# Three scalings of normalised chunks move between the evacuations of the transposes

## The chip, the cores and the metric

The kernel runs on the eight cores of one Trainium2 chip, each core on its own part of the input. The time of a run is device microseconds of the slowest core. Besides the times there is one profiled execution, whose trace gives every instruction of the slowest core (and, on demand, of the others) with its start, its duration and what it waited for. In the text, TensorE (PE in the rows) does matrix products and transposes, VectorE (DVE) and ScalarE (ACT) element-wise work, GpSimd (POOL) casts and issues loads, and SyncE (SP) issues the other transfers.

## The reference, cut to what matters

One layer of a hybrid decoder over x of shape (4, 2048, 2048), with 16 learned tokens ahead of each sequence. The normalised input is projected to five groups of columns. Half of the mixer is a gated linear recurrence; the other half, which the change touches, is a convolution module:

```python
def conformer_conv(u, dw_w, dw_b, ln_w, ln_b, pw_w, pw_b):
    v = u[..., :D_CONF] * jax.nn.sigmoid(u[..., D_CONF:])
    v = causal_depthwise_conv(v, dw_w, dw_b)
    v = jax.nn.silu(layer_norm(v, ln_w, ln_b))
    return v @ pw_w + pw_b
# layer_norm: (x - mu) * rsqrt(var + eps) * w + b, mu and var over the 1024 channels
# y = concat(y_lru * silu(g_lru), conformer * silu(g_conf)) @ w_out
# out = x + rms_norm(y)
```

## The kernel before

Each core computes 1024 of its own positions (and, for the recurrence, the 1040 ahead of them). Every engine runs its own program, written out by hand, in that program's order; the engines are tied together by counting semaphores.

The stretch around the change lies between the projections and the output product, at about 411 to 492 us. The convolution's result lies in the tile C: 64 groups of 16 channels, in a layout whose partitions are 8 phases of the position by 16 channels. It is handled in eight chunks of eight groups each (chunk a is groups 8a to 8a+7, 128 x 1024 numbers). For each chunk:

- VectorE subtracts the mean (`centre(a)`, line 1148) and multiplies by the reciprocal deviation (`norm(a)`, line 1155, here called the scaling; it raises the count `v_cn`).
- ScalarE waits for `v_cn`, and applies weight, bias and swish, eight instructions per chunk (`silu_s(a)`, line 824, into SP_, named sprime in the rows). After each chunk it takes one gate from PSUM (`silu_gc`, line 806).
- TensorE waits for the swish and transposes the chunk's eight groups into one PSUM bank (`turn_tokens(a)`, line 551).
- VectorE copies that bank to the tile TT (`evac_t1(a)`, line 1174, raises `v_t1`).
- TensorE waits for `v_t1` and transposes back with the channels on the partitions (`turn_channels(a)`, line 563).
- VectorE copies that to the tile ST (`evac_t2(a)`, line 1179).

TensorE interleaves these transposes with the last projection, that of the gate (line 339 with the tile hnt, sixteen pieces m of 16 matmuls each; 2m and 2m+1 share weights). `turn_tokens(a)` stands behind piece a + 7 and `turn_channels(a)` behind piece a + 8, so the order is: piece 7, tokens 0, piece 8, tokens 1, channels 0, piece 9, tokens 2, channels 1, and so on:

```python
                if 7 <= m < 15:
                    turn_tokens(m - 7)
                if m >= 8:
                    turn_channels(m - 8)
```

`turn_tokens(a)` from a = 2 on also waits for copy a - 2 (`v_t1` at a - 1), and `turn_channels(a)` from a = 2 on for `v_t2` at a - 1. `turn_channels(0)` also waits for the last gates of the recurrence (`a_r` and `a_i` at 40), which ScalarE computes ahead of its first swish.

After the transposes TensorE runs the pointwise projection (line 604, sixteen groups of eight matmuls; groups 4 to 7 wait for ScalarE's last four gates, groups 8 to 15 for VectorE's results of eight groups before) and the output product (line 613). VectorE closes the recurrence's last block (line 1040 and the scans of lines 1045 and 1060, which need ScalarE's square roots of line 765, then line 1067), and evacuates the pointwise projection (line 1197). GpSimd issues the loads of w_out (line 1243) when pieces of the projection or transposes are over and so their buffers are free; SyncE issues the load of the post-norm weights (line 1367) behind these and behind the scan's state (line 1054).

Of the kernel before, what the change touches and what calls it, by code (L numbers as in the profile page):

```python
# [137 lines left out]
def build_program():  # L138
# [39 lines left out]
    with stack:  # L178
# [676 lines left out]
        def _(e):  # L855
# [180 lines left out]
            def inject(own, j):  # L1036
                i, x = (IO, XO) if own else (IP, XP)
                e.wait_ge(S.a_m, 2 * j + (2 if own else 1))
                e.wait_ge(S.v_i, chain_n(own, j, 1 if own else 2))
                e.tensor_tensor(out=i, in0=i, in1=x, op=ALU.mult).then_inc(S.v_u, 1)  # L1040
# [103 lines left out]
            def centre(a):  # L1144
                if a == 0:
                    e.wait_ge(S.a_c2, 16)
                cc = C[:, 8 * a:8 * a + 8, :]
                e.tensor_tensor(out=cc, in0=cc, in1=MU.unsqueeze(1).broadcast_to([128, 8, 128]),  # L1148
                                op=ALU.subtract).then_inc(S.v_sub, 1)

            def norm(a):
                e.wait_ge(S.a_rstd, 1)
                e.wait_ge(S.v_sub, a + 1)
                cc = C[:, 8 * a:8 * a + 8, :]
                e.tensor_tensor(out=cc, in0=cc, in1=RSTD.unsqueeze(1).broadcast_to([128, 8, 128]),  # L1155
                                op=ALU.mult).then_inc(S.v_cn, 1)
# [7 lines left out]
            for a in range(4):  # L1164
                norm(a)
                centre(4 + a)
            for a in range(4, 8):
                norm(a)

            def evac_t1(a):  # L1170
                e.wait_ge(S.t_t1, a + 1)
                if a >= 2:
                    e.wait_ge(S.t_t2, a - 1)
                e.tensor_copy(out=TT[a % 2].rearrange("n q g c -> n g q c"),
                              in_=PST[6 + a % 2].rearrange("n g (q c) -> n g q c", q=NQ)).then_inc(S.v_t1, 1)

            def evac_t2(a):
                e.wait_ge(S.t_t2, a + 1)
                e.tensor_copy(out=ST[:, a, :, :], in_=PST[3 + a % 2]).then_inc(S.v_t2, 1)

            for a in range(8):
                evac_t1(a)
                if a > 0:
                    evac_t2(a - 1)
            evac_t2(7)
            inject(False, 7)
            scan_p(7)
# [281 lines left out]
```

## Time and profile before

| | |
|---|---|
| time, median of 3 runs | 611.79 us (611.58 to 612.38) |
| profiled execution, its own time | 612.12 us |
| its span, slowest core (core 0) | 610.6 us |
| spans of the eight cores | 605.3 to 610.6 us |
| TensorE busy | 575.5 us, 94% of the span |
| VectorE, ScalarE, GpSimd busy | 339.9, 295.5, 85.7 us |

The time is a little longer than the span, which runs from the first to the last instruction of the slowest core. Busy shares are means over stages with different limits, and matrix products are pipelined, so a TensorE that is 94% busy has not much idle time but may run at a lower clock; the granted clock is given as a share of full speed.

### The profile page before, as it was taken

Reading aid. Unit: us, or ns where it says so; the run is one execution under the profiler, and the core shown is the slowest. Engines: PE = TensorE matmul, PEld = TensorE weight load, DVE = VectorE, ACT = ScalarE, POOL = GpSimd, SP = SyncE. Lnnn points to the kernel's source line nnn. Section 1 sums busy time; section 2 is a strip of 40 time slices with the busy share of each in tenths; the row PEclk is TensorE's granted clock in tenths of the full one; section 3 lists DMA queues with packets and bytes.
Section 4 is the critical chain, followed back from the end, with each engine's and each line's share of the span. In section 5 each row is a group of like instructions: output and inputs, shape, how many; then the busy total and the mean of one; then the engine's idle time right before and its main releaser. Section 6 shows DMA issues by size and latency. Waiting matters only on the chain.

```text
span 610.6 us, 10940 instructions; the slowest of 8 cores (605.3 to 610.6 us)
## 1 busy us (share of the span) xinstructions
PE 575.5 (94%) x3816; PEld 319.8 (52%) x3872; DVE 339.9 (56%) x500; ACT 295.5 (48%) x450; POOL 85.7 (14%) x129
## 2 busy tenths in 40 slices
PE   4579999999999999999999999999799999999994
PEld 1568855555455555555555555554455444444442
DVE  4255546551124586878787787839435715344443
ACT  2449466651124657576757667528992004221211
POOL 1002000000102141322313140622120000000000
PEclk9979999999999999999999999999899999999998
DMA  7998999954899464444444453399995403334442
GB/s 177 221 239 241 220 226 236 235 120 89 154 170 166 79 105 78 86 77 78 79 79 78 79 87 70 60 161 168 168 173 116 191 1 138 137 139 137 164 175 77
DMA packets 30407, 83.57 MB, mean 137 GB/s; under 512 B 11249, under 2 KB 11377, under 8 KB 26993
## 3 DMA queue, kind: packets, MB, share of 16 engines
q0 software_dynamic: 11952, 43.52, 42.5%
q1 hardware_dynamic: 18402, 39.34, 20.8%
q8 instruction: 33, 0.54, 0.4%
q14 instruction: 20, 0.16, 0.1%
HBM read 115.82 MB, written 10.55 MB: 207 GB/s over the span
## 4 chain that ended last, share of the span: by engine, by line
PE 86%; DMA 5%; DVE 4%; issue 3%; ACT 1%; DVEq 0%; SPq 0%; ACTq 0%
PE ps L339 50%; PE ps L613 18%; DMA xs<-xo 5%; PE ps L604 4%; PE ps L467 4%; PE ps L494 3%; PE ps L330 2%; DVE c L1148 1%; PE ps L477 1%; PE ps L481 1%; PE ps L563 1%; DVE c L1155 1%; PE ps L551 0%; DVE hnb L892 0%; DVE ip L1045 0%
## 5 line engine op out<-in xcount | busy, mean ns | idle before, releaser
L339 PE MATMUL ps<-hnt,win 128*128 128x512 bf16 (+3 forms) x1456 | 262.1, 335 | 10.8 <-ACT hnt L652 3.9
L339 PEld LDWEIGHTS ps<-hnt,win 128*128 128x128 bf16 x1488 | 130.2, 100 | 122.2 <-issue 11.3
L848 ACT ACTIVATE jk<-ps 128x512 bf16<-128x512 f32 x32 | 19.1, 597 | 109.6 <-PE ps L613 109.3
L339 PE MATMUL ps<-hntp,win 128*128 128x346 bf16 (+2 forms) x576 | 66.0, 266 | 1.2 <-issue 1.1
L613 PE MATMUL ps<-wout,yl 128*128 128x512 bf16 x251 | 59.6, 379 | 0.3
L613 PE MATMUL ps<-wout,yc 128*128 128x512 bf16 x251 | 59.4, 379 | 0.3
L339 PEld LDWEIGHTS ps<-hntp,win 128*128 128x128 bf16 x576 | 42.8, 97 | 21.9 <-issue 1.4
L1208 DVE TENSOR_TENSOR outt<-ps,npost 128x512 f32<-128x512 f32 x32 | 22.0, 690 | 45.5 <-ACT jk L848 45.0
L1240 POOL DMA_DIRECT2D win<-w_in_r x36 | 19.2, 535 | 192.0 <-PE ps L339 113.3
L643 ACT ACTIVATE jk<-xs 128x2048 bf16<-128x2048 f32 (+1 forms) x17 | 32.4, 1906 | 25.2 <-DMA xs<-xo 20.5
L892 DVE SCALAR_TENSOR_TENSOR hnb<-xs,vecs,npre 128x2048 bf16<-128x2048 f32 (+1 forms) x17 | 40.0, 2351 | 1.8
L613 PEld LDWEIGHTS ps<-wout,yc 128*128 128x128 bf16 x256 | 25.1, 98 | 30.2
L613 PEld LDWEIGHTS ps<-wout,yl 128*128 128x128 bf16 x256 | 25.0, 98 | 30.2
L1248 POOL CAST xcbp<-xmp 128x346 bf16<-128x346 f32 (+1 forms) x24 | 30.9, 1288 | 24.3 <-DVE xmp L1025 24.2
L905 DVE SCALAR_TENSOR_TENSOR v<-ps,vecs,sg 128x512 bf16<-128x512 f32 x16 | 11.9, 749 | 35.7 <-PE ps L339 33.9
L467 PE MATMUL ps<-xl,dg__59 128*128 128x346 bf16 (+2 forms) x153 | 30.4, 336 | 0.4
L777 ACT ACTIVATE csq<-c 128x512 f32<-128x512 f32 x16 | 10.1, 630 | 38.7 <-DVE c L1091 38.7
L742 ACT ACTIVATE rp<-ps,vecs 128x346 f32<-128x346 f32 (+1 forms) x24 | 13.2, 549 | 30.5 <-DVE vecs L1054 16.6
L339 PE MATMUL ps<-hnt,wine 128*128 128x512 bf16 x124 | 27.4, 379 | 0.2
L604 PE MATMUL ps<-st,pw 128*128 128x512 bf16 x125 | 27.5, 379 | 0.2
L824 ACT ACTIVATE sprime<-c,vecs 128x128 bf16<-128x128 f32 x64 | 25.5, 498 | 2.2 <-DVE c L1155 2.2
L330 PE MATMUL ps<-ident,hnb 128*128 128x128 bf16 (+1 forms) x272 | 19.6, 230 | 6.3 <-DVE hnb L892 5.8
(128 smaller groups left out, 696.8 us busy)
## 6 DMA issues: line engine op xcount, KB each, us to landing
win<-w_in_r POOLq DMA_DIRECT2D x36, 512.0 KB, 8.6
dg<-taps POOLq DMA_DIRECT2D x16, 640.0 KB, 7.7
xs<-xo SPq DMA_DIRECT2D x8, 1024.0 KB, 12.8
xs<-xp SPq DMA_DIRECT2D x8, 1024.0 KB, 15.8
wout<-w_out POOLq DMA_DIRECT2D x16, 512.0 KB, 12.5
xe<-xo SPq DMA_DIRECT2D x8, 1024.0 KB, 5.3
out<-outt SPq DMA_DIRECT2D x32, 256.0 KB, 2.1
vd<-v SPq DMA_DIRECT2D x8, 264.0 KB, 10.1
```

Of the source, the lines that this page charges most:

```text
L330: ins = e.transpose(out=PST[TB + k // 8][:, k % 8, 0:n], in_=HNB[i % 3][0:n, k * 128:(k + 1) * 128], identity=ident[0:n, 0:n])
L339: ins = e.matmul(out, lhsT=WIN[win_slot(q)][:, k, :], rhs=rhs(k), start=(k == 0), stop=(k == KT - 1))
L467: ins = e.matmul(b[:, 0:n], lhsT=dg4[:, j * 4 + k, :], rhs=XL[j % 2][:, o + k:o + k + n], start=(k == 0), stop=(k == 3))
L604: ins = e.matmul(PSB[PW_BANK[m % 8]], lhsT=PW[ci][:, co * 128:(co + 1) * 128], rhs=ST[:, ci, 4 * hh:4 * hh + 4, :].rearrange("p a b -> p ( ...
L613: return e.matmul(PSB[(i % 2) * 4 + dsl], lhsT=y[:, cc % 8, i * 128:(i + 1) * 128], rhs=WOUT[cc][:, dsl * 512:(dsl + 1) * 512], start=(cc ...
L643: e.activation(out=JK[0:n, :], in_=XS[i % 4][0:n, :], func=AF.Square, accum_out=SQ[i]).then_inc(S.a_sq, 1)
L824: e.activation(out=SP_[:, g, :], in_=C[:, g, :], func=AF.Silu, bias=vcol("lnbP", g), scale=vcol("lnwP", g)).then_inc(S.a_s, 1)
L848: e.activation(out=JK2, in_=PSB[(i % 2) * 4 + dsl], func=AF.Square, accum_out=OSQ[i][:, dsl:dsl + 1]).then_inc(S.a_osq, 1)
L892: e.scalar_tensor_tensor(out=HNB[i % 3][0:n, :], in0=XS[i % 4][0:n, :], scalar=RS[i], in1=NPRE[0:n, :], op0=ALU.mult, op1=ALU.mult).then_i ...
L1208: e.tensor_tensor(out=OUTT[i % 2][:, sl], in0=PSB[(i % 2) * 4 + dsl], in1=NPOST[:, sl], op=ALU.mult).then_inc(S.v_on, 1)
L1240: e.dma_start(out=WIN[win_slot(q)], in_=win_d[WIN_COL[q]]).then_inc(d_win[win_slot(q)], 16)
L1248: e.tensor_copy(out=(XCBO if own else XCBP)[:, t0:t0 + n], in_=(XO if own else XP)[:, t0:t0 + n]).then_inc(S.p_xcb, 1)
```

## The change

The scalings of chunks 5, 6 and 7 leave the place ahead of the copies and stand one by one behind the copies: chunk 5 behind `evac_t1(0)`, chunk 6 behind `evac_t1(1)` and `evac_t2(0)`, chunk 7 behind `evac_t1(2)` and `evac_t2(1)`. The scaling of chunk 4 stays where it was. Nothing else is changed, on VectorE or elsewhere.

```diff
             for a in range(4):
                 norm(a)
                 centre(4 + a)
-            for a in range(4, 8):
-                norm(a)
+            norm(4)
...
                 evac_t1(a)
                 if a > 0:
                     evac_t2(a - 1)
+                if a < 3:
+                    norm(5 + a)
             evac_t2(7)
             inject(False, 7)
             scan_p(7)
```

## Rows read from the trace of the kernel before

**Rows 1.** The cores: span and mean granted TensorE clock of each.

```profile
core 0: 610.6 us, clock 0.988
...
core 3: 609.2 us, clock 0.994
```

**Rows 2.** The waits, 405 to 500 us: total us, times, longest us.

```profile
PE ps L563 <- DVE tt L1174: 3.4, 1, 3.4
...
ACT sprime L824 <- DVE c L1155: 2.2, 1, 2.2
```

**Rows 3.** The chain that ended last, 424 to 464 us: start, us, what.

```profile
428.11 3.49 DVE c L1155 x3
431.60 0.61 DVE tt L1174
432.21 0.35 issue
```

**Rows 4.** The same chain, 490 to 612 us, where TensorE's part ends.

```profile
594.12 8.60 PE ps L613 x39
602.72 0.02 issue
```

**Rows 5.** TensorE's timeline: start, us, line, operation, [idle before <- releaser].

```profile
424.69 0.61 PE L551 MATMUL ps<-ident,sprime 128*128 128x128 bf16 x8
...
428.59 0.61 PE L551 MATMUL ps<-ident,sprime 128*128 128x128 bf16 x8
432.56 1.01 PE L563 MATMUL ps<-ident,tt 128*128 128x128 bf16 x8 [3.36 <-DVE tt L1174]
...
437.88 0.61 PE L551 MATMUL ps<-ident,sprime 128*128 128x128 bf16 x8
438.33 0.61 PE L563 MATMUL ps<-ident,tt 128*128 128x128 bf16 x8
...
442.23 0.61 PE L551 MATMUL ps<-ident,sprime 128*128 128x128 bf16 x8
...
464.62 27.57 PE L604 MATMUL ps<-st,pw 128*128 128x512 bf16 x125
```

**Rows 6.** VectorE's timeline, from the last scalings on.

```profile
426.98 4.62 DVE L1155 TENSOR_TENSOR c<-c,rstd 128x1024 f32<-128x1024 f32 x4
431.52 1.28 DVE L1174 COPY tt<-ps 128x1024 bf16<-128x1024 bf16 x2
...
465.28 1.23 DVE L1040 TENSOR_TENSOR ip<-ip,xmp 128x1040 f32<-128x1040 f32 x1
...
475.84 6.02 DVE L1197 SCALAR_TENSOR_TENSOR yc<-ps,vecs,yc 128x512 bf16<-128x512 f32 x9
```

**Rows 7.** Windows: us, busy time (and instructions) of each engine, PEclk, DMA share, GB/s.

```profile
428.60:432.50 3.90, 0.60 (x9) 0.42 (x7) 3.90 (x5) 3.90 (x11) 1.05 (x2) 0.95 1.04 173
432.50:438.10 5.60, 5.54 (x28) 2.90 (x29) 0.99 (x2) 5.60 (x15) 0.00 (x0) 0.73 1.06 168
...
446.80:464.60 17.80, 17.66 (x133) 10.15 (x134) 5.15 (x8) 14.67 (x18) 2.11 (x4) 1.00 1.04 180
```

**Rows 8.** TensorE's timeline on core 3, at the same place.

```profile
430.90 1.00 PE L563 MATMUL ps<-ident,tt 128*128 128x128 bf16 x8 [3.36 <-DVE tt L1174]
...
436.47 0.61 PE L551 MATMUL ps<-ident,sprime 128*128 128x128 bf16 x8
```

**Rows 9.** ScalarE's timeline: swish of chunks 2 and 7, a root, three gates.

```profile
426.52 3.19 ACT L824 ACTIVATE sprime<-c,vecs 128x128 bf16<-128x128 f32 x8
...
444.75 3.21 ACT L824 ACTIVATE sprime<-c,vecs 128x128 bf16<-128x128 f32 x8
...
455.82 1.16 ACT L765 ACTIVATE xmp<-xmp,vecs 128x1040 f32<-128x1040 f32 x1
...
459.34 1.84 ACT L806 ACTIVATE yc<-ps,vecs 128x512 bf16<-128x512 f32 x3
```

**Rows 10.** SyncE's queue, 405 to 520 us: its waits, and its timeline.

```profile
SPq L1366 <- DVE vecs L1054: 4.8, 1, 4.8
...
469.99 0.35 SPq L1367 DMA_DIRECT2D npost<-post_bc  x1
```

## The prediction

> **What bounds the kernel now.** I read the cores first: core 0 is the slowest, and core 3, 1.4 us behind it, is next [rows 1]. The profiled execution took 612.12 us for a span of 610.6 us, so 1.52 us lie around the span; it stands 0.33 us above the median of 611.79 us.
>
> Then the waits between 405 and 500 us, the stretch around the change. TensorE waits for VectorE once, 3.4 us at line 563 (the second transposes) for the copy of line 1174 [rows 2]. The chain of waits says what that copy was late for: its last links ahead of line 563 are three of the scalings of line 1155, then the copy itself (0.61 us), then 0.35 us until TensorE starts [rows 3]. From there TensorE carries the chain to 602.72 us, so whatever TensorE gains at line 563 reaches the end unless something else becomes late [rows 4].
>
> TensorE's timeline shows the place. The transposes of chunk 0 (line 551) are over at 424.69 + 0.61 = 425.30; a projection of 16 matmuls and the transposes of chunk 1 (428.59) follow; those eight take 8 x 0.0556 = 0.45 us from start to start, as the step from line 551 at 437.88 to line 563 at 438.33 shows. So TensorE is free for line 563 at 429.04, and starts at 432.56 [rows 5]. VectorE's timeline shows why: at 426.98 it begins four scalings in a row, and the copy of chunk 0, whose input was ready at 425.30, starts at 431.52. The step from scaling to scaling is (431.52 - 426.98) / 4 = 1.135 us, a little under the 1.22 us that one lasts, because neighbours overlap [rows 6].
>
> Last, the clock. The granted clock is 0.95 over 428.6 to 432.5, 0.73 over 432.5 to 438.1, and 1.00 over 446.8 to 464.6 [rows 7]. 0.73 is a mean over the two levels: 0.54 of 5.6 us, 3.0 us, at 1.2 GHz, the rest at 2.4 GHz. TensorE's idle stretch is followed by a slow one.
>
> **The change, part by part.** No operation is added or removed, no DMA moved; three scalings (chunks 5, 6, 7) change places in VectorE's queue.
>
> (1) Copy 0 starts 3 x 1.135 = 3.41 us earlier, at 428.11, and ends at 428.11 + 0.69 = 428.80 (0.69 from 431.52 to the 432.21 at which the chain has it end [rows 3, 6]). With the same 0.35 us to TensorE [rows 3], line 563 can start at 429.15. TensorE is free at 429.04, so 0.11 us of the wait stays. Gain: 432.56 - 429.15 = 3.41 us.
>
> (2) The slow stretch behind the wait goes with it. From line 563 to the next line 551 took 437.88 - 432.56 = 5.32 us; the same work one turn later took 442.23 - 438.33 = 3.90 us [rows 5]. Difference: 1.42 us. On core 3 it is 436.47 - 430.90 - 3.90 = 1.67 us [rows 8], so the size differs by core. Bounds: 0 if the dip comes all the same, 1.67 if core 0 has the larger one in other executions. I take 1.42, the row of the slowest core.
>
> The Trainium skill speaks against this term: "TensorE: Matmul & The Clock Gate", section "A second HAM failure mode: psum-queue depth-cycling", says that short idles between groups of matmuls that cycle through PSUM banks can make the clock swing back and forth. By it the dip would stay and the sum be 3.41; the trace disagrees so far, since the same cycling of projections and transposes goes on from 446.8 to 464.6 us at 1.00 [rows 7]. I keep 1.42.
>
> (3) Where the moved scalings go. In the new order VectorE takes copy 0 at 428.11, scaling 5 at 428.72 (a copy's step is 0.61 us, as in the chain [rows 3]), copy 1 at 429.86, the copy of line 1179 at 430.47, scaling 6 at 431.08 to 432.3. Copy 2 then waits for TensorE's transposes, which come at 429.15 + 3.90 = 433.05 and end about 433.6; the second line 1179 follows at about 434.2, scaling 7 at 434.8 to 436.0. They fill time in which VectorE was waiting for TensorE. Who needs them: ScalarE starts the swish of chunk 7 at 444.75, since it takes 3.65 us per chunk from 426.52 (chunk 2) on, five chunks later 444.75 [rows 9]; scaling 7 has 8.8 us of cover. By the same spacing chunk 5 is due at 437.46 and chunk 6 at 441.11; scalings 5 and 6 (ends 429.9 and 432.3) have 7.5 and 8.8 us. Copy 1, now behind scaling 5, ends at 430.55 and is wanted at 433.5: 2.9 us of cover. Price: nothing. If a cover is gone, each further microsecond goes to ScalarE, at first not to the end.
>
> (4) What is late next. TensorE now asks for each swish 4.83 us sooner. Chunk 2 ends at 426.52 + 3.19 = 429.71 and is wanted at 433.05: 3.3 us of cover. Then ScalarE turns every 3.65 us and TensorE every 4.35 (437.88 to 442.23), so the cover grows by 0.7 us a turn; ScalarE does not become the bound. After the transposes VectorE's chain (line 1040 at 465.28, lines 1045 to 1067, then line 1197 from 475.84) shifts with TensorE to 460.45; it needs the root of ScalarE at 455.82 + 1.16 = 456.98, which does not move: 3.5 us of cover [rows 6, 9]. The pointwise projection shifts as a whole, from 464.62 to 459.79; its sixteen groups take 27.57 us, 1.72 each [rows 5]. Its groups 4 to 7 need ScalarE's last four gates, done at about 459.34 + 1.84 + 0.6 = 461.8 at the latest, and they start at 466.7 to 471.8. Its ninth group needs the first line 1197, which keeps its distance: 478.4 against 476.6 now, 1.8 us of cover. No cost.
>
> (5) Transfers. The loads of w_out are released by TensorE's steps and so start up to 4.83 us sooner. SyncE waited 4.8 us for the scan's state after the last of them had landed and issued its next load at 469.99 [rows 10], so they were down by about 465.1; the output projection begins 27 us later. The next load, too, hangs on VectorE's chain and comes 4.83 us sooner. No cost.
>
> **Sum.** 3.41 + 1.42 = 4.83 us off the profiled execution: 612.12 - 4.83 = 607.3 us. Core 3 loses 3.41 + 1.67 = 5.08 and stays behind core 0. Against the median: 611.79 - 4.83 = 606.96, about 607.0 us, which is the forecast.
>
> **The rivals.**
>
> A, the sum: chance 0.78.
>
> B, the wait goes but the dip of the clock comes anyway, here or at another place: 611.79 - 3.41 = 608.4 us. For it: dips differ by core. Against it: the 1.00 of the later turns [rows 7]. Chance 0.10. The Trainium skill's rule on cycling through banks, named in step 2, would end here.
>
> C, TensorE waits in the same place for something else, or the gain is given back behind it: 611.8 us, unchanged. Line 563 for chunk 0 also waits for two gates of ScalarE; they precede all the swishes and so were over long before 426.52. Downstream the smallest cover is copy 1's 2.9 us, then ScalarE's 3.3. To give back all 4.83 us, one of them would have to be late by its cover and 4.83 more. Chance 0.07.
>
> D, slower: scaling 7, which now stands behind copies that wait for TensorE, starves ScalarE. The place is the swish of chunk 7 at 444.75. Up to 8.8 us later than my 436.0 costs nothing. Beyond it ScalarE slides; its root reaches VectorE's chain late after 3.5 us more, the ninth group of the pointwise projection is late after another 1.8, and the run is slower than before after 4.83 more: a scaling 7 that ends beyond 454.9 us. At 458 the price would be 3.1 us, 614.9. It waits for two transposes that TensorE can do at 433.05, so nothing in the rows takes it there. Chance, with every other cause of a slower run: 0.05.
> The Trainium skill's "PSUM — Partial Sum Buffer", section "Engine vs sequencer instructions", says that VectorE's queue is strictly first in, first out, which is what D needs. The trace agrees: a copy ready at 425.30 started at 431.52 behind its four predecessors [rows 6].
>
> That the change does not do what it says is no case of its own: the order of VectorE's queue is the order of the program, and three scalings leave it.
>
> **How the numbers follow.** Forecast 607.0. A alone runs from 606.4 (1.67 in place of 1.42, and the lowest run, 0.2 under the median) to 607.8 (the highest run is 0.6 above the median, plus a little wait left at line 563). The range takes in B with as much spread and a like margin below: 605.8 to 609.0; left out are C and D, 0.12. A change under 0.2%, 1.2 us, can't be told from none here. A and B are both faster: 0.88. C: same, 0.07. D: slower, 0.05.
>
> **What would show it.** Step 1: line 563's first wait falls from 3.4 to about 0.1 us, and VectorE's row at 426.98 has one scaling in place of four, the copy right behind it. Step 2: granted clock 1.00 in the stretch that had 0.73, and 3.9 us from the first line 563 to the next line 551. Step 3: single scalings inside what were VectorE's waits for line 551, and ScalarE still waiting only once for line 1155, 2.2 us [rows 2]. Step 4: swish and roots at their old times, the pointwise projection 4.8 us sooner. Wrong would be: a new wait of TensorE at line 551 or 563, a dip of the clock elsewhere, or an end that moves less than the start of the pointwise projection.

## The result, and the profile after

The median fell from 611.79 to 608.14 us over five executions each; the ratio is 0.9929, with a 95% interval of 0.9911 to 0.9946, which is 607.4 us (606.3 to 608.5) against 611.79. One of the five executions of the changed kernel was disturbed (692.65 us); the medians here and in the table below count such executions, the ratios leave them out. The forecast was 607.0 us. The profiled execution took 607.00 us for a span of 605.4 us.

Lines of the program behind the moved scalings have numbers that differ by one to three from kernel to kernel: the copies of lines 1174 and 1179 are 1173 and 1178 here. The waits of the changed kernel between 405 and 500 us, now on core 4, the slowest (total us, times, longest us). TensorE's wait at line 563 [rows 2] is no longer among them; ScalarE still waits once for a scaling, 2.2 us.

```profile
DVE tt L1173 <- PE ps L551: 15.7, 6, 3.1
...
DVE st L1178 <- PE ps L563: 3.0, 1, 3.0
ACT sprime L824 <- DVE c L1155: 2.2, 1, 2.2
```

TensorE's timeline at the place of [rows 5], with the columns start, us, line, operation:

```profile
424.39 0.61 PE L551 MATMUL ps<-ident,sprime 128*128 128x128 bf16 x8
425.06 3.40 PE L339 MATMUL ps<-hnt,win 128*128 128x512 bf16 x15
428.29 0.61 PE L551 MATMUL ps<-ident,sprime 128*128 128x128 bf16 x8
428.85 0.61 PE L563 MATMUL ps<-ident,tt 128*128 128x128 bf16 x8
429.30 3.62 PE L339 MATMUL ps<-hnt,win 128*128 128x512 bf16 x16
432.75 0.61 PE L551 MATMUL ps<-ident,sprime 128*128 128x128 bf16 x8
...
459.49 27.57 PE L604 MATMUL ps<-st,pw 128*128 128x512 bf16 x125
```

Line 563 starts 0.56 us after the second line 551, where it took 432.56 - 428.59 = 3.97 us before; eight transposes take 0.45, so 0.11 us of waiting is left. From line 563 to the next line 551 it is 3.90 us, before it was 5.32.

VectorE's timeline, which answers to [rows 6]: the four scalings in a row have become one, and the other three stand between copies.

```profile
426.68 1.22 DVE L1155 TENSOR_TENSOR c<-c,rstd 128x1024 f32<-128x1024 f32 x1
427.81 0.68 DVE L1173 COPY tt<-ps 128x1024 bf16<-128x1024 bf16 x1
428.42 1.21 DVE L1155 TENSOR_TENSOR c<-c,rstd 128x1024 f32<-128x1024 f32 x1
429.55 0.68 DVE L1173 COPY tt<-ps 128x1024 bf16<-128x1024 bf16 x1
430.15 0.68 DVE L1178 COPY st<-ps 128x1024 bf16<-128x1024 bf16 x1
430.75 1.21 DVE L1155 TENSOR_TENSOR c<-c,rstd 128x1024 f32<-128x1024 f32 x1
433.54 0.69 DVE L1173 COPY tt<-ps 128x1024 bf16<-128x1024 bf16 x1 [1.58 <-PE ps L551]
434.14 0.68 DVE L1178 COPY st<-ps 128x1024 bf16<-128x1024 bf16 x1
434.74 1.22 DVE L1155 TENSOR_TENSOR c<-c,rstd 128x1024 f32<-128x1024 f32 x1
```

The windows show the clock (the last three columns are granted clock, DMA share and GB/s). The stretch that had 0.95 and 0.73 [rows 7] has 1.00:

```profile
428.30:432.75 4.45, 4.45 (x33) 2.47 (x32) 3.66 (x5) 4.45 (x12) 1.05 (x2) 1.00 1.02 171
...
434.00:441.00 7.00, 7.00 (x45) 3.64 (x44) 3.24 (x5) 7.00 (x19) 1.05 (x2) 1.00 1.04 170
```

The difference of the two profiled executions, 612.12 - 607.00 = 5.12 us, can be laid out along TensorE's rows. The first line 551 starts 424.69 - 424.39 = 0.30 us sooner, which is no work of the change. From there to the pointwise projection it took 464.62 - 424.69 = 39.93 us and takes 459.49 - 424.39 = 35.10: 4.83 us. (In both rows the record of the projection's first matmul is missing, so both starts read 0.22 us late and the difference stands.) From the pointwise projection to the end of the span it is 145.98 and 145.91: 0.07. Around the span lie 1.60 us in place of 1.52: -0.08. The sum is 5.12.

### The profile page after: what moved, and what is told of

It is laid out like the page before. It is cut to its first block, busy times and chain, and to the rows that moved or that the text cites. A ratio compares the mean times of both kernels' runs of the same rounds, so it can differ in the third digit from the quotient of the medians.

```text
span 605.4 us, 10940 instructions; the slowest of 8 cores (600.4 to 605.4 us)
## 1 busy us (share of the span) xinstructions
PE 573.1 (95%) x3816; PEld 318.1 (53%) x3872; DVE 339.7 (56%) x500; ACT 295.4 (49%) x450; POOL 85.7 (14%) x129
## 4 chain that ended last, share of the span: by engine, by line
PE 87%; DMA 7%; issue 2%; DVE 2%; ACT 1%; DVEq 0%; SPq 0%; ACTq 0%
PE ps L339 52%; PE ps L613 18%; DMA xs<-xo 7%; PE ps L604 5%; PE ps L467 4%; PE ps L494 3%; PE ps L330 2%; PE ps L477 1%; PE ps L481 1%; PE ps L563 1%; PE ps L551 1%; DVE hnb L892 0%; DVE ip L1045 0%; PE ps L504 0%; DVE outt L1215 0%
## 5 line engine op out<-in xcount | busy, mean ns | idle before, releaser
L339 PEld LDWEIGHTS ps<-hnt,win 128*128 128x128 bf16 x1488 | 128.7, 99 | 120.9 <-issue 9.4
## 6 DMA issues: line engine op xcount, KB each, us to landing
wout<-w_out POOLq DMA_DIRECT2D x16, 512.0 KB, 17.2
```

The lines of the kernel that those rows point to most:

```text
L339: ins = e.matmul(out, lhsT=WIN[win_slot(q)][:, k, :], rhs=rhs(k), start=(k == 0), stop=(k == KT - 1))
```

## The experiments

The start of a core's transposes varies by up to 6.7 us from core to core and from execution to execution (418.04 to 424.69 us over the traces below and those of before and after), and the time of a run is that of the core which comes last. So each experiment is read twice: by its time, and core by core from the first line 551 (the start of chunk 0's transposes) to the end of the span, which leaves the earlier stages out. All lengths in this table are read from TensorE's timelines and the spans of all eight cores, in us. The kernel before was run again beside the experiments (median 612.18 us beside e1 to e4, 611.80 beside e5 to e7), and the ratios are to those runs.

| kernel | second line 551 to first line 563 | from there to the next line 551 | first line 551 to the end | median time | ratio to before (95%) |
|---|---|---|---|---|---|
| before | 3.96 to 3.97 | 5.32 to 5.59 | 185.91 to 186.19 | 611.79 | |
| after | 0.56 | 3.89 to 3.90 | 181.01 to 181.29 | 608.14 | 0.9929 (0.9911 to 0.9946) |
| e1_again | 0.56 to 0.57 | 3.89 to 3.90 | 181.07 to 181.31 | 606.46 | 0.9919 (0.9897 to 0.9942) |
| e2_fill | 3.75 to 3.76 | 3.89 to 3.90 | 184.19 to 184.39 | 609.46 | 0.9957 (0.9941 to 0.9973) |
| e3_one, cores 0, 2, 4, 7 | 2.83 to 2.84 | 5.58 | 184.98 to 185.09 | 610.24 | 0.9971 (0.9956 to 0.9986) |
| e3_one, cores 1, 3, 5, 6 | 2.83 to 2.84 | 3.89 to 3.90 | 183.34 to 183.49 | the same run | |
| e4_two | 1.69 to 1.70 | 3.89 to 3.90 | 182.16 to 182.55 | 607.34 | 0.9933 (0.9910 to 0.9956) |
| e5_four | 0.44 to 0.45 | 3.90 | 180.91 to 181.07 | 606.84 | 0.9927 (0.9912 to 0.9943) |
| e6_late5 | 0.56 to 0.61 | 3.89 to 3.90 | 181.05 to 181.10 | 606.46 | 0.9917 (0.9904 to 0.9929) |
| e7_late6 | 0.56 to 0.57 | 3.89 to 3.90 | 185.21 to 185.29 | 611.22 | 0.9990 (0.9977 to 1.0003) |

**e1_again: is anything given back?** The changed kernel, unaltered.

> The changed kernel once more, unaltered. Theory 1 (the gain is a wait of 3.41 us plus a stretch at the lower clock of 1.4 to 1.7 us, and nothing is given back): from the start of the first transposes of line 551 to the end of the span every core takes 4.8 to 5.1 us less than it did before (185.9 us on core 0 before), so 180.8 to 181.1 us, and the median of the whole falls by 4.8 to 5.1 us; any other difference of the whole lies ahead of the first transposes. Theory 2 (part of the gain is given back behind the transposes): that stretch falls by less than 4.5 us on some cores.

Measured: 181.07 to 181.31 us on all eight cores, against 185.91 to 186.19 before, 4.6 to 5.1 us less whichever cores are compared; 606.46 us, 0.9919 of before. The stretch was forecast at 180.8 to 181.1, so at most 0.2 us is given back on some cores; theory 2, which needs a gain below 4.5, falls. The medians of this one kernel differ by 1.7 us (606.46 here, 608.14 above). In the two profiled executions (605.44 and 607.00) the difference lies ahead of the transposes: on the slowest cores the first line 551 starts at 422.66 and 424.39, and the rest takes 181.24 and 181.01.

**e2_fill: the lower clock by itself.** VectorE's order of before is kept, and TensorE works while it waits.

```diff
             def turn_channels(a):
-                e.wait_ge(S.v_t1, a + 1)
                 if a == 0:
                     e.wait_ge(S.a_r, 40)
                     e.wait_ge(S.a_i, 40)
+                    for k in range(56):
+                        e.transpose(out=PST[3][:, k % 8, :], in_=HNT[:, k % 8, 0:128], identity=ident)
+                e.wait_ge(S.v_t1, a + 1)
```

> The kernel before, with the wait kept and filled: ahead of the wait of the first transposes back, TensorE makes 56 transposes of a part of the normalised input into the bank that these transposes then overwrite, 56 x 0.0556 = 3.1 us, so 0.4 us of idle time is left of 3.5. VectorE's order is that of the kernel before. Theory 1: the first transposes back start as late as before, but the clock stays at 1.00 behind them; 3.90 us instead of 5.3 to 5.6 to the next line 551, and the whole is 1.4 to 1.7 us faster than before, about 610.2 us. Theory 2 (the slow stretch is not due to the idle time): the step stays at 5.3 to 5.6 us and the time is that of before.

Measured: the step behind the wait is 3.89 to 3.90 us on every core, at a granted clock of 1.00 (cores 0 and 7), though VectorE's copy is as late as before. TensorE's timeline on core 7, its slowest, with the added transposes at line 560 and line 563 now at 565:

```profile
428.21 0.61 PE L551 MATMUL ps<-ident,sprime 128*128 128x128 bf16 x8
428.65 3.29 PE L560 MATMUL ps<-ident,hnt 128*128 128x128 bf16 x56
431.96 0.61 PE L565 MATMUL ps<-ident,tt 128*128 128x128 bf16 x8
432.41 3.62 PE L339 MATMUL ps<-hnt,win 128*128 128x512 bf16 x16
435.86 0.61 PE L551 MATMUL ps<-ident,sprime 128*128 128x128 bf16 x8
```

and VectorE's there, still with four scalings ahead of the copy:

```profile
426.59 4.63 DVE L1157 TENSOR_TENSOR c<-c,rstd 128x1024 f32<-128x1024 f32 x4
431.13 1.29 DVE L1176 COPY tt<-ps 128x1024 bf16<-128x1024 bf16 x2
```

So the second term of the sum exists without the first: the run is 0.9957 of before, and from the first line 551 to the end 1.9 us shorter (184.27 against 186.16 on core 3). 1.67 of that is the step, as forecast for that core; the other 0.21 was not expected: these transposes start 0.14 us after the copy's end (431.82 to 431.96 on core 7), where it took 0.35 before [rows 3]. That is not the clock, and it may come from the order of the waits, which the edit also changes: the wait for the copy now stands behind the two for the gates (see the last section).

"TensorE: Matmul & The Clock Gate" of the Trainium skill, section "What's actually happening", says that the throttled clock is the default and that activity releases it. The trace agrees with it here: transposes whose result nobody reads kept the clock up as well as real work did.

**e3_one and e4_two: part of the change.** In e3_one only the scaling of chunk 7 moves, in e4_two those of 6 and 7.

```diff
-            norm(4)
+            for a in range(4, 7):      # e4_two: range(4, 6)
+                norm(a)
...
-                if a < 3:
-                    norm(5 + a)
+                if a == 0:             # e4_two: if a < 2: norm(6 + a)
+                    norm(7)
```

> A third of the change: chunk 7's scaling alone moves, to behind the first copy; those of chunks 5 and 6 stay ahead of it. Theory 1: the first transposes back start 1.135 us earlier than before, 2.4 us after TensorE is free instead of 3.5; the gain is 1.1 us if a slow stretch of full size follows that idle time, 2.5 to 2.8 us if none does, so 609.0 to 610.7 us. Theory 3 (the slow stretch is in proportion to the idle time): 1.135 plus about 0.5, 610.2 us.

> Two thirds of the change: the scalings of chunks 6 and 7 move to behind the first and the second copy, that of chunk 5 stays. Theory 1: the first transposes back start 2.27 us earlier, 1.25 us after TensorE is free; the gain is 2.3 us if a slow stretch follows, 3.7 to 4.0 us if none does, 607.8 to 609.5 us. Theory 3: 2.27 plus about 1.0, 608.5 us.

Measured: the step to line 563, eight transposes (0.45) and the wait, falls by 1.13 us for each scaling moved, from 3.97 to 2.84, 1.70 and 0.56. The slow stretch does not follow in proportion: in e3_one it is there in full on four cores and not at all on the other four, and in e4_two on none. The two cases of e3_one, first core 0, then core 1:

```profile
426.26 0.61 PE L563 MATMUL ps<-ident,tt 128*128 128x128 bf16 x8 [2.23 <-DVE tt L1174]
426.70 5.30 PE L339 MATMUL ps<-hnt,win 128*128 128x512 bf16 x16
431.84 0.61 PE L551 MATMUL ps<-ident,sprime 128*128 128x128 bf16 x8
```

```profile
431.40 0.61 PE L563 MATMUL ps<-ident,tt 128*128 128x128 bf16 x8 [2.22 <-DVE tt L1174]
431.84 3.62 PE L339 MATMUL ps<-hnt,win 128*128 128x512 bf16 x16
435.29 0.61 PE L551 MATMUL ps<-ident,sprime 128*128 128x128 bf16 x8
```

The idle time is the same to 0.01 us, the sixteen matmuls after it take 5.30 or 3.62. A window of each core behind its wait shows the granted clock (third from the end), 0.65 and 1.00:

```profile
428.00:431.50 3.50, 3.50 (x12) 1.36 (x11) 0.23 (x1) 3.50 (x10) 0.00 (x0) 0.65 1.04 169
```

```profile
431.50:437.00 5.50, 5.50 (x44) 3.19 (x43) 2.79 (x5) 5.50 (x15) 0.53 (x1) 1.00 1.07 184
```

Core for core against before, the former gain 0.9 to 1.2 us and the latter 2.6 to 2.8 from the first line 551 on, about the two values of theory 1; theory 3 has no core. What decides which core gets the slow stretch the traces do not show. In e4_two every core gains 3.6 to 4.0.

**e5_four: the rest of the wait.** The scaling of chunk 4 moves too, and 5 to 7 one turn further.

```diff
-            norm(4)
...
-                if a < 3:
-                    norm(5 + a)
+                if a < 4:
+                    norm(4 + a)
```

> All four scalings leave the place ahead of the first copy: chunk 4 behind the first copy, 5, 6 and 7 one turn later each than in the changed kernel. Theory 1: the first copy starts 1.135 us earlier than in the changed kernel, but TensorE is free only 0.45 us after the start of its second transposes of line 551, so the step from there to line 563 falls from 0.56 to 0.45 us and the stretch from the first transposes to the end by 0.11 us, to 181.0 us; the whole can't be told from the changed kernel, about 606.5 us. Theory 2 (a scaling that comes a turn later makes ScalarE late, with a new wait of TensorE): slower than the changed kernel by 1 us or more.

Measured: the step to line 563 is 0.45 us, the eight transposes alone, and the stretch to the end 180.91 to 181.07 us. The last 0.11 us of the wait is gone, and in time the kernel can't be told from the changed one (0.9927 and 0.9929 of before).

**e6_late5 and e7_late6: how late may a scaling come?** The scaling of chunk 7 moves further down, behind copy 5 or copy 6.

```diff
-                if a < 3:
+                if a < 2:
                     norm(5 + a)
+                if a == 5:             # e7_late6: a == 6
+                    norm(7)
```

> The changed kernel with chunk 7's scaling moved three turns further down, behind the sixth copy of the first kind and the fifth of the second. By the rows of the changed kernel it then ends 24.6 us after the start of the first transposes (446.07 + 1.22 - 422.68 on core 0), 4.5 us after ScalarE wants it (20.1), so ScalarE and its square roots come 4.6 us later. Theory 1 (the covers worked out beforehand hold): TensorE wants that swish 2.2 us after it is done, and the roots make VectorE's closing chain about 1.1 us late, under its cover of 1.8 us; no cost, 181.1 us from the first transposes to the end, the whole as the changed kernel. Theory 2 (what ScalarE loses reaches the end): 4.6 us slower than the changed kernel.

> The same, one more turn down: chunk 7's scaling behind the seventh copy of the first kind and the sixth of the second. It ends 29.0 us after the start of the first transposes, 8.9 us too late for ScalarE. Theory 1: TensorE waits about 2.3 us at the last line 551 (wanted 30.1 us after the first transposes, swish done at 32.2), with a slow stretch of 1.7 us behind it on some cores; VectorE's closing chain is 3.2 us late behind the later TensorE, 1.4 more than its cover, so TensorE waits there for another 1.4 us where no slow stretch came first. In all 3.7 to 4.0 us more than the changed kernel, 184.8 to 185.1 us from the first transposes to the end. Theory 2: 9 us slower.

Measured for e6_late5: no cost, 181.05 to 181.10 us. ScalarE does wait (core 3, its slowest; the longest is the last number), and so does VectorE's closing chain, and it ends there:

```profile
ACT sprime L824 <- DVE c L1155: 6.6, 2, 4.4
...
DVE ip L1040 <- ACT xmp L765: 1.3, 1, 1.3
```

For e7_late6, 185.21 to 185.29 us, about 4.2 us more than the changed kernel; 3.7 to 4.0 was expected, and 9 by theory 2. Nearly the whole gain is gone, 0.9990 of before. On core 3 the price is two waits of TensorE:

```profile
456.52 0.61 PE L551 MATMUL ps<-ident,sprime 128*128 128x128 bf16 x8 [2.25 <-ACT sprime L824]
...
461.31 14.25 PE L604 MATMUL ps<-st,pw 128*128 128x512 bf16 x64
476.94 8.36 PE L604 MATMUL ps<-st,pw 128*128 128x512 bf16 x38 [1.38 <-DVE yc L1200]
```

On core 0 there is one wait, with a slow stretch behind it that takes the place of the second:

```profile
457.12 0.93 PE L551 MATMUL ps<-ident,sprime 128*128 128x128 bf16 x8 [2.23 <-ACT sprime L824]
457.84 1.06 PE L563 MATMUL ps<-ident,tt 128*128 128x128 bf16 x8
458.69 4.59 PE L339 MATMUL ps<-hnt,win 128*128 128x512 bf16 x16
```

Both end within 0.08 us of each other, since it is VectorE's closing chain, late through ScalarE's roots, that decides when the ninth group of the pointwise projection may start. The 0.2 to 0.5 us above the expectation are seen in the starts: on core 3 that ninth group would have come at 461.31 + 8 x 1.73 = 475.1 and came at 476.94, 1.8 us later, where 1.4 was expected (the wait shown, 1.38, is counted from the modelled end of the matmul before). The expectation had too large a cover, that is too much time to spare, as step 4 below works out.

## Why the prediction was right, point by point

**Step 1, the wait.** 0.56 us in place of 3.97, so 3.41 us, on all eight cores; 0.11 us of waiting was left as forecast, and e5_four took it away.

**Step 2, the clock.** The stretch went from 5.32 to 3.90 us on core 0's terms (1.42) and from 5.57 on core 3's (1.67). e2_fill measures it apart from the wait. Rival B, the dip that comes all the same, did not occur: 3.89 to 3.90 us on all eight cores of the changed kernel, in both of its traces. By "TensorE: Matmul & The Clock Gate" of the Trainium skill, section "A second HAM failure mode: psum-queue depth-cycling", the clock could have kept swinging. The trace disagrees for this stretch: projections and transposes go on cycling through the banks, with the clock at 1.00.

**Step 3, the moved scalings.** They cost nothing, as forecast. One size was a little off: scaling 7 ends 434.74 + 1.22 - 424.39 = 11.6 us after the first line 551, where the forecast had 436.0 - 424.69 = 11.3, since copy 2 starts 0.79 us after the transposes that it waits for (432.75 to 433.54) and the forecast had about 0.55. The cover is 8.5 us and not 8.8 (ScalarE's next swish starts at 444.47).

**Step 4, what is late next.** Nothing, as forecast. The closing chain kept its 3.5 us to the root. The ninth group's cover was 1.5 us and not 1.8: on core 3 of the changed kernel the group is due at 457.27 + 8 x 1.73 = 471.1, and the result it needs is there at 468.71 + 0.74 = 469.45, 0.14 us ahead of the earliest start; the forecast had left out these 0.14 us and counted from a start that reads 0.22 us late. e6_late5 and e7_late6 spend these covers on purpose. They also size rival D: it needs ScalarE to be late by more than the covers of the roots and of the ninth group, and its place and its order were right. Its price was not: by its terms, 8.8 us of cover and then 3.5 + 1.8, a scaling that ends 29.0 us after the first line 551 (452.37 + 1.22 - 424.64 in e7_late6) would cost 29.0 - 11.3 - 8.8 - 5.3 = 3.6 us against the changed kernel, and it cost 4.2. Of the 0.6, 0.3 is the ninth group's smaller cover, and 0.17 is the time from the root's end to line 1040 (465.31 to 465.48 on core 3), which the 3.5 left out. TensorE's own wait at the last line 551, which D does not name, lies inside this delay and adds nothing.

**Step 5, the transfers.** This step missed in its times, at no cost. The forecast had SyncE's next load 4.83 us sooner, bound by VectorE's chain as before [rows 10]. After, it starts at 465.77, 41.4 us after the first line 551 in place of 45.3, so 3.9 us sooner, and what SyncE waits for last is now w_out itself:

```profile
SPq L1366 <- DMA wout<-w_out: 273.2, 1, 273.2
...
465.77 0.35 SPq L1368 DMA_DIRECT2D npost<-post_bc  x1
```

So w_out lands about 41 us after the first line 551 as it did before (465.1 - 424.69 = 40.4), although its loads are released sooner: the median from issue to landing grew from 12.5 to 17.2 us. The DMA share is above 1.0 in both kernels' windows of this stretch, which speaks for transfers bound by their own rate; that was not tested. The output product begins 21 us later, at about 487, so it is hidden.

**The sum.** 4.83 us was forecast for the way from the first line 551 to the pointwise projection, and 4.83 was measured on the slowest cores; for core 3 it was 5.08 forecast and 39.96 - 34.89 = 5.07 measured. Core 0 has the smallest slow stretch of the eight before (5.32 of 5.32 to 5.59 us), so on the others the change is worth up to 0.3 us more. What the time adds or takes beyond that comes mostly from the start of the kernel, which the change doesn't touch. That the profiled execution took 607.00 us, the forecast to the digit, is therefore luck: the other profiled execution of this kernel, in e1_again, took 605.44, and the interval of the ratio spans 606.3 to 608.5.

## What to carry to other kernels

An engine's program order decides which waiting engine is served first: before an operation for later use, ask whether an evacuation that another engine is already waiting for could go ahead of it. A wait of TensorE costs more than its length if the clock falls behind it, and in these runs that addition came nearly whole (1.4 to 1.7 us) or not at all. In a kernel whose cores start unevenly, compare the stretch behind a common instruction core by core, and the effect of a small change is seen to a tenth of a microsecond where the run's time hides it.

## What the runs showed of the hardware

After one and the same idle time of 2.2 us, TensorE ran on at 2.4 GHz (granted clock 1.00) on four cores and fell for a while to the 1.2 GHz level on the four others (0.69 over the 5.58 us behind the wait in e3_one, core 0), in e3_one as in e7_late6, with about 1.7 us lost or nothing; after 3.4 us idle (before) all eight cores lost 1.4 to 1.7 us, and after 1.1 us (e4_two) none did.

How soon TensorE starts once the result it waits for is there does not hang on whether it stood idle. Line 563 of chunk 0 came 0.34 to 0.36 us after the copy's end on every core, after 3.4 us of idle time (before), after 1.1 (e4_two) and when TensorE had been at work until 0.11 us ahead of it (the changed kernel). In e2_fill it was 0.14 to 0.15 us; but in e7_late6 it was also 0.14 to 0.15 at the ninth group of the pointwise projection, on the four cores where TensorE had stood idle there for 1.4 us. These cases differ in the program: for line 563 of chunk 0 two more waits, for the gates, stand between the wait for the copy and the transposes, in e2_fill and at the ninth group none does. At the last line 551 of e7_late6 one more wait stands there, and the start came 0.25 to 0.26 us after ScalarE's end. About 0.1 us for each wait that stands behind the one that ends last would fit all three; no run changes the order of the waits alone, so this is not shown.
